# A decoder trunk on one core: v normed by VectorE, the bias product over 128 rows, and a finer opening

## The diff under test

- `v_nat` is normed by VectorE alone: 32 operations on one group each (scale and gain in one), two behind each of four units of gate_u's block 1 and three behind each of eight units of blocks 2 and 3. Before, VectorE multiplied by the scale in two passes over half of v, and GpSimd by the gain in two more.
- `bias_parts` has 128 rows instead of 2, cleared by VectorE at the start; the rows behind the first two stay zero. The bias product is over 128 rows. The bias is loaded after the mean of v, no longer after GpSimd's passes.
- The stream x is loaded in eight pieces of two tiles instead of four of four. The first two weight units are loaded, split and multiplied tile by tile. The other tiles of x are turned two at a time, behind units 0 to 5 of block 0.
- The squares of the stream all stand behind the splits of block 0 on ScalarE; the scale per row is spread (a small product) in block 1 instead of block 0; there are fewer filler products at the start (`keep_busy`); GpSimd's loads wait for the fourth used unit instead of for x, and take over two gain loads from ScalarE's queue.

```diff
--- before.py
+++ after.py
@@ -138,9 +138,9 @@
     mix_parts = place("mix_parts", [P, KT, 2, T], F32R, arena + 32 * KB)
     ws_t = place("ws_t", [P, G, P], F32, arena + 64 * KB)
     v_gain = place("v_gain", [P, D], F32, arena + 72 * KB)
-    bias_row = place("bias_row", [1, G, P], F32, arena + 72 * KB)
-
-    bias_parts = place("bias_parts", [2, G, P], F32R, arena + 56 * KB)
+    bias_row = place("bias_row", [1, G, P], F32, arena + 80 * KB)
+
+    bias_parts = place("bias_parts", [P, G, P], F32R, arena + 56 * KB)
     bias_low = place("bias_low", [1, G, P], F32R, arena + 48 * KB)
     v_square = place("v_square", [P, G, P], F32, arena + 80 * KB)
     ws_nat = place("ws_nat", [P, G, P], F32, arena + 32 * KB)
@@ -202,13 +202,17 @@
         def sem(name):
             return ctx.enter_context(nc.semaphore(name))
 
-        x_loaded = [sem(f"x_loaded{c}") for c in range(NB)]
+        x_loaded = [sem(f"x_loaded{c}") for c in range(KT // UK)]
+        first_loaded = [sem(f"first_loaded{u}") for u in range(2)]
+        first_hi = sem("first_hi")
+        first_split = sem("first_split")
         mix_gains_loaded = sem("mix_gains_loaded")
         gains_loaded = sem("gains_loaded")
         taps_loaded = sem("taps_loaded")
         spatial_loaded = sem("spatial_loaded")
         v_gain_loaded = sem("v_gain_loaded")
         bias_loaded = sem("bias_loaded")
+        bias_cleared = sem("bias_cleared")
         bias_hi = sem("bias_hi")
         bias_split = sem("bias_split")
         bias_ready = sem("bias_ready")
@@ -277,6 +281,11 @@
                 return (2, 7)[half]
             return 2 * h_ + half + (4 if ph is a_out else 0)
 
+        OPENING = 2
+
+
+        X_PIECES = [(UK * c, UK) for c in range(KT // UK)]
+
         def mixing_bank(g2):
 
             return (g2 + 4) % 8
@@ -336,7 +345,7 @@
 
         SCORES, SUMS, SOFTPLUS, SPLIT, WEIGHTS = 2, 5, 6, 7, 9
 
-        STREAM_BEFORE = [0, 2, 3, 4]
+        STREAM_BEFORE = {0: (0,), 1: (1,), 2: (2,), 3: (3,), 4: (4, 5), 5: (6,), 6: (7,)}
 
         V_UNITS = NB * v_in.units
 
@@ -363,19 +372,27 @@
         def _(sp):
             def load_stream(c):
 
-                sp.dma_start(h[:, :, c * BLK:(c + 1) * BLK], x[0, :, c * BLK:(c + 1) * BLK].rearrange(
+                first, tiles = X_PIECES[c]
+                cols = slice(first * P, (first + tiles) * P)
+                sp.dma_start(h[:, :, cols], x[0, :, cols].rearrange(
                     "(a p) d -> p a d", p=P)).then_inc(x_loaded[c], 16)
 
             def load_pair(ph, i, fresh=False):
                 for hb in range(2):
                     for u in range(ph.units):
                         k = hb * ph.units + u
-                        if fresh and k in STREAM_BEFORE:
-                            load_stream(STREAM_BEFORE.index(k))
+                        if fresh:
+                            for c in STREAM_BEFORE.get(k, ()):
+                                load_stream(c)
                         if not (fresh and k < RING):
 
                             sp.wait_ge(unit_split, i * (2 * ph.units) + (ph.first + k - RING + 1))
                         rows = ph.w[u * UK * P:(u + 1) * UK * P, bass.ds(ph.column(i, hb), BLK)]
+                        if fresh and k < OPENING:
+
+                            sp.dma_start(raw[:, k, 0, :], rows[0:P, :]).then_inc(first_loaded[k], 16)
+                            sp.dma_start(raw[:, k, 1, :], rows[P:2 * P, :]).then_inc(raw_loaded[k], 16)
+                            continue
                         sp.dma_start(raw[:, k % RING, :, :],
                                      rows.rearrange("(k p) n -> p k n", p=P)).then_inc(raw_loaded[k % RING], 16)
 
@@ -419,7 +436,7 @@
                 pool.dma_start(post_gain[:, :], POST_GAIN[s].unsqueeze(0).to_broadcast([P, D])
                                ).then_inc(post_gain_loaded, 16)
 
-            pool.wait_ge(x_loaded[NB - 1], 16)
+            pool.wait_ge(unit_used, RING)
             pool.dma_start(ws_nat[:, :, :], a_w_spatial[0].rearrange("g t s -> t g s")).then_inc(spatial_loaded, 16)
             for layer in range(2):
                 row = layer * (TAPS + 1)
@@ -427,6 +444,9 @@
                                ).then_inc(taps_loaded, 16)
                 pool.dma_start(conv_rows[0:2 * FT, row + TAPS, :], ffn_conv_b[layer].rearrange("(f p) -> f p", p=P)
                                ).then_inc(taps_loaded, 16)
+            pool.dma_start(gain_rows[2 * KT:4 * KT, :], pre_ffn_g.rearrange("l (k p) -> (l k) p", p=P)
+                           ).then_inc(gains_loaded, 16)
+            pool.dma_start(gain_rows[4 * KT:5 * KT, :], kv_norm_g.rearrange("(k p) -> k p", p=P)).then_inc(gains_loaded, 16)
             pool.dma_start(v_gain[:, :], a_v_norm_g[0:1, :].to_broadcast([P, D])).then_inc(v_gain_loaded, 16)
             pre_rsqrt(0)
             pool.wait_ge(spatial_loaded, 16)
@@ -436,14 +456,7 @@
 
             rsqrt(v_scale[:, :, :].rearrange("p a g -> p (a g)"), v_mean[:, :, :].rearrange("p a g -> p (a g)"),
                   NH * G, v_step, v_step, 5)
-            for half in range(NH):
-
-                pool.wait_ge(v_step, 7 + half)
-                if half == 0:
-                    pool.wait_ge(v_gain_loaded, 16)
-                vh = v_nat[:, half, :, :].rearrange("p g d -> p (g d)")
-                pool.tensor_tensor(vh, vh, v_gain[:, :], ALU.mult).then_inc(v_normed, 1)
-            pool.wait_ge(v_normed, NH)
+            pool.wait_ge(v_step, 4)
             pool.dma_start(bias_row[:, :, :], a_b_spatial).then_inc(bias_loaded, 16)
             pool.wait_ge(bias_split, 1)
             pool.dma_start(bias_parts[1:2, :, :], bias_low[:, :, :]).then_inc(bias_ready, 16)
@@ -513,7 +526,9 @@
                         act.wait_ge(h_new[half], NB * (t - 1) + c + 1)
                     act.wait_ge(squared, NH * NB * t)
                 else:
-                    act.wait_ge(x_loaded[c], 16)
+                    for piece, (first, tiles) in enumerate(X_PIECES):
+                        if first // TB == c:
+                            act.wait_ge(x_loaded[piece], 16)
                 if t + c:
                     act.wait_ge(pre_squared, NB * t + c)
                 for half in range(NH):
@@ -554,9 +569,6 @@
             act.dma_start(gain_rows[0:2 * KT, :], pre_mix_g.rearrange("l (k p) -> (l k) p", p=P)
                           ).then_inc(mix_gains_loaded, 16)
             act.preload_act_table_set("gelu_apprx_tanh_and_others")
-            act.dma_start(gain_rows[2 * KT:4 * KT, :], pre_ffn_g.rearrange("l (k p) -> (l k) p", p=P)
-                          ).then_inc(gains_loaded, 16)
-            act.dma_start(gain_rows[4 * KT:5 * KT, :], kv_norm_g.rearrange("(k p) -> k p", p=P)).then_inc(gains_loaded, 16)
             def turn_and_split(t, ph):
                 slot_keep(t, (0,))
                 units(ph.first, 2, 3)
@@ -586,21 +598,26 @@
                 slot_keep(t, (10,))
 
 
+            def opening_high(u, kk):
+                act.wait_ge(raw_loaded[u] if kk else first_loaded[u], 16)
+                act.copy(w_hi[:, u, kk, :], raw[:, u, kk, :]).then_inc(unit_hi if kk else first_hi, 1)
+
             act.wait_ge(gains_ready, 1)
-            x_high(0, range(0, 2))
-            units(0, 0, 1)
-            x_high(0, range(2, TB))
-            units(0, 1, 2)
-            square_stream(0, 0)
-            x_high(0, range(TB, 2 * TB))
+            x_high(0, (0,))
+            opening_high(0, 0)
+            x_high(0, (1,))
+            opening_high(0, 1)
+            x_high(0, (2,))
+            opening_high(1, 0)
+            x_high(0, (3,))
+            opening_high(1, 1)
             units(0, 2, 3)
-            square_stream(0, 1)
-            x_high(0, range(2 * TB, 3 * TB))
-            units(0, 3, RING + 2)
-            x_high(0, range(3 * TB, KT))
-            square_stream(0, 2)
-            square_stream(0, 3)
-            units(0, RING + 2, gate_v.units)
+            for u in range(2, gate_v.units):
+                x_high(0, range(UK * u, UK * u + UK))
+                if u + 1 < gate_v.units:
+                    units(0, u + 1, u + 2)
+            for c in range(NB):
+                square_stream(0, c)
 
 
             def gelu_v(b):
@@ -638,6 +655,7 @@
                     units(gate_u.unit(b), RING + 2, U)
                 if b == 2:
                     act.wait_ge(bias_loaded, 16)
+                    act.wait_ge(bias_cleared, 1)
                     act.copy(bias_parts[0:1, :, :], bias_row[:, :, :]).then_inc(bias_hi, 1)
 
 
@@ -941,26 +959,36 @@
                                              op0=ALU.mult, op1=ALU.subtract).then_inc(kv_ready, 1)
 
             link(dve.memset(conv_in[:, :, 0:PAD], 0.0))
+            dve.memset(bias_parts[:, :, :].bitcast(F32), 0.0).then_inc(bias_cleared, 1)
             dve.wait_ge(gains_turned, 1)
             dve.tensor_copy(gains[:, 0:2 * KT], ps[:, 3, 0:2 * KT]).then_inc(gains_ready, 1)
             dve.wait_ge(gains_ready, 1)
-            x_low(0, range(0, 2))
```

(119 more changed lines are left out.)

## The program it belongs to

```python
D_MODEL, SEQ, CHUNK, G_A, D_FF = 2048, 256, 128, 16, 5632    # DEPTH = 2: one layer A, one layer B

def chunked_gmlp(h, w_in, v_g, w_s, b_s, w_out):
    uv = jax.nn.gelu(h @ w_in)                               # 256x2048 @ 2048x4096
    u, v = jnp.split(uv, 2, axis=-1)
    v = rms_norm(v.reshape(B, S, G_A, GD_A), v_g.reshape(G_A, GD_A))   # per group of 128
    v = v.reshape(B, S // CHUNK, CHUNK, G_A, GD_A)
    w = w_s * causal[None]
    mixed = jnp.einsum('gts,bnsgd->bntgd', w, v) + b_s.T[None, None, :, :, None]
    return (u * mixed.reshape(B, S, D_A)) @ w_out

for layer in range(DEPTH):
    hn = rms_norm(h, pre_mix_g[layer])
    mix = chunked_gmlp(hn, ...)            # layer 0; layer 1 is stick-breaking attention
    h = h + rms_norm(mix, post_mix_g[layer])
    f = conv_ffn(rms_norm(h, pre_ffn_g[layer]), ...)
    h = h + rms_norm(f, post_ffn_g[layer])
```

## Baseline

| | |
|---|---|
| time, median of 3 runs (lowest to highest) | 2164.62 us (2163.86 to 2164.66) |
| the profiled execution: its own time, its span | 2163.7 us, 2161.4 us |
| TensorE matmuls busy | 2140.9 us (99% of the span) |
| VectorE, ScalarE, GpSimd busy | 1436.4, 1016.7, 43.9 us |
| first weight product starts | 10.28 us |
| unit 1 ends, on TensorE (start of the next turns) | 16.72 us |
| squares of the stream on ScalarE, 512 columns of both halves (start 16.00 in the chain) | 1.23 us |
| one w_lo unit on VectorE, one w_hi unit on ScalarE | 1233 ns, 1050 ns (mean) |

### Its profile

How to read it: one execution, slowest core, us unless ns; L and a number is a source line. 1 busy time by engine, 2 the same in 40 slices (tenths; PEclk the granted TensorE clock), 3 DMA queues, 4 the chain that set the end, 5 groups by cost and what they waited for, 6 DMA issues and landing times.

```text
span 2161.4 us, 32161 instructions
## 1 busy us (share of the span) xinstructions
PE 2140.9 (99%) x11319; PEld 1833.4 (85%) x11319; DVE 1436.4 (66%) x1726; ACT 1016.7 (47%) x1171; POOL 43.9 (2%) x56
## 2 busy tenths in 40 slices
PE   9999999999999999999999999999999999999998
PEld 7888888888888888888888888888888888888887
DVE  5485577777787775444765675577777878774444
ACT  5444464444444444433654574454444444444442
POOL 1030000000000000000000000000000000000000
PEclk9999999999999999999999999999999999999999
DMA  8555656666666666556466545556666666566554
GB/s 276 183 179 170 193 153 203 191 192 185 188 190 193 186 196 208 189 186 203 161 190 190 180 146 166 195 166 195 185 184 195 192 187 191 177 222 196 193 193 150
DMA packets 208237, 406.26 MB, mean 188 GB/s; under 512 B 12496, under 2 KB 12608, under 8 KB 207520
## 3 DMA queue, kind: packets, MB, share of 16 engines
q1 hardware_dynamic: 206784, 398.51, 59.2%
q0 software_dynamic: 1248, 6.67, 0.9%
q10 hardware_dynamic: 128, 0.04, 0.0%
HBM read 403.06 MB, written 2.10 MB: 187 GB/s over the span
## 4 chain that ended last, share of the span: by engine, by line
PE 96%; DVE 2%; ACT 1%; issue 1%; DMA 0%; POOL 0%; DVEq 0%; POOLq 0%; ACTq 0%
PE ps L1320 36%; PE ps L1323 18%; PE ps L1334 13%; PE ps L1335 13%; PE ps L1336 13%; PE ps L1287 1%; DVE w_lo L817 1%; PE ps L1290 1%; PE ps L1251 0%; PE ps L1473 0%; PE ps L1408 0%; PE ps L1540 0%; PE ps L1511 0%; ACT w_hi L484 0%; DVE x_parts L930 0%
## 5 line engine op out<-in xcount | busy, mean ns | idle before, releaser
L817 DVE TENSOR_TENSOR w_lo<-raw,w_hi 128x1024 fp32r<-128x1024 f32 x752 | 922.5, 1233 | 653.8 <-ACT w_hi L484 648.9
L484 ACT CAST w_hi<-raw 128x1024 fp32r<-128x1024 f32 x752 | 784.2, 1050 | 957.3 <-PE ps L1323 522.1
L1320 PE MATMUL ps<-x_parts,w_hi 128*128 128x512 f32 x3136 | 1088.3, 394 | 1.2 <-DVE w_lo L817 1.2
L1323 PE MATMUL ps<-x_parts,w_lo 128*128 128x256 f32 x3136 | 869.5, 277 | 0.0
L1320 PEld LDWEIGHTS ps<-x_parts,w_hi 128*128 128x128 f32 x3136 | 588.0, 187 | 138.0 <-issue 1.6
L1323 PEld LDWEIGHTS ps<-x_parts,w_lo 128*128 128x128 f32 x3136 | 589.1, 188 | 0.0
L1334 PE MATMUL ps<-w_hi,g_parts 128*128 128x512 f32 x704 | 274.0, 389 | 0.0
L1336 PE MATMUL ps<-w_hi,g_parts 128*128 128x512 f32 x704 | 273.9, 389 | 0.0
L1335 PE MATMUL ps<-w_lo,g_parts 128*128 128x512 f32 x704 | 273.9, 389 | 0.0
L1336 PEld LDWEIGHTS ps<-w_hi,g_parts 128*128 128x128 f32 x704 | 132.1, 188 | 27.5
L1334 PEld LDWEIGHTS ps<-w_hi,g_parts 128*128 128x128 f32 x704 | 132.1, 188 | 27.5
(11 more groups left out here) (161 smaller groups left out, 1719.1 us busy)
## 6 DMA issues: line engine op xcount, KB each, us to landing
raw<-in_ffn_w_up SPq DMA_DIRECT2D x352, 512.0 KB, 3.6
raw<-in_ffn_w_down SPq DMA_DIRECT2D x176, 512.0 KB, 4.6
raw<-in_a_w_in SPq DMA_DIRECT2D x64, 512.0 KB, 4.4
raw<-in_a_w_out SPq DMA_DIRECT2D x32, 512.0 KB, 4.7
raw<-in_b_w_q SPq DMA_DIRECT2D x32, 512.0 KB, 4.7
raw<-in_w_k SPq DMA_DIRECT2D x32, 512.0 KB, 4.7
raw<-in_w_v SPq DMA_DIRECT2D x32, 512.0 KB, 4.6
raw<-in_b_w_o SPq DMA_DIRECT2D x32, 512.0 KB, 4.4
```

The lines of the kernel that those rows point to most:

```text
L484: act.copy(w_hi[:, slot, :, :], raw[:, slot, :, :]).then_inc(unit_hi, 1)
L817: dve.tensor_tensor(w_lo[:, slot, :, :], raw[:, slot, :, :], w_hi[:, slot, :, :].bitcast(F32), ALU.subtract).then_inc(unit_split, 1)
L1320: pe.matmul(ps[:, bank + m, :], w_hi[:, slot, kk, m * P:(m + 1) * P], src[:, kt, :, :].rearrange("p a t -> p (a t)"), start=first, stop=False,
L1323: mm = pe.matmul(ps[:, bank + m, 0:T], w_lo[:, slot, kk, m * P:(m + 1) * P], src[:, kt, HI, :], start=False, stop=last, skip_group_check=True)
```

## On the chip

The edit hardly moved the run time (-0.24%).

| | before | after |
|---|---|---|
| time, median (lowest to highest), 12 runs each on one chip | 2165.1 us (2163.86 to 2165.7) | 2160.1 us (2158.43 to 2161.41) |
| the profiled execution: its own time, its span | 2163.7, 2161.4 us | 2159.99, 2157.9 us |
| first product of gate_v | 10.28 | 6.51 |
| first product of block 1 of gate_v | 38.08 | 36.01 |
| first transpose of ws_nat, behind block 1 | 59.85 | 59.94 |

The ratio of after to before is 0.9976, with a 95% interval of 0.9969 to 0.9983: the kernel became faster by 5.0 us, in the interval 3.7 to 6.7 us. The profiled execution of before was 1.4 us under its median, that of after was at its median, so the two traces differ by only 3.5 us. Behind the first product of a_out the two traces run alike: the span ends 3.5 us earlier, and that product starts 3.55 us earlier.

The account below looks back on a forecast made before the run. The prediction took TensorE, 99% busy, to bound the kernel. Minus 2.3 (opening), minus 1.2 (norm of v) and minus 2.1 (bias products) summed to minus 5.6, 2159.0 us; range 2156.3 to 2162.6.

Parts of the forecast that it names:

- the opening: Start of gate_v: first product near 6.1, block 1 at 35.1 instead of 37.9, row spread counted; net minus 2.3 us.
- the norm of v: In gate_u: VectorE passes beside GpSimd's cost TensorE 1.24 us; 32 small operations fit in VectorE's idle time; minus 1.2 us.
- the bias products: Mixing ahead of a_out: bias products over 128 rows save 0.27 us in each of eight groups; minus 2.1 us.
- The first seam: Mixing: from a bias product to the product behind it, 0.41 us with 2 rows, 0.31 expected with 128.
- The second: Mixing: eight mixing products ahead of the next bias product, 1.09 us with 2 rows, 0.92 expected with 128.
- the moved row spread: Block 1 of gate_v: the row spread, moved there from block 0, adds 0.5 us.
- The 14.0: Block 0 of gate_v: unit 1 ends near 14.0 instead of 16.7, with twelve products at about 0.47, the rest at 0.23.
- The trap of the opening: Ahead of block 1 of gate_v: four squares, 1.23 us each, stand together before its first cast; TensorE waits about 2.5 us.

## Looking back

### Why the prediction was right, and where its steps missed

The forecast was 2159.0 us, 5.6 less than before, and the change measured 5.0 less (2165.1 to 2160.1 us, ratio 0.9976, interval 0.9969 to 0.9983); measured a second time it was 6.7 less (2165.8 to 2159.1). The direction and the size held, but that the total came so near is in part luck. The forecast was made up of 2.3 us for the opening, 1.2 for the norm of v and 2.1 for the bias products. In the profiled executions these stretches gave 0.1 lost, 0.75 gained and 2.9 gained: one term was too small, one too large, and the one for the opening, in these traces, was not there at all, because of a mechanism that was not foreseen. The errors go in opposite directions.

**The main cause: the bias product over 128 rows.** The prediction took 2.1 us off for the seams between the 2-row bias products and the mixing products over 128 rows. The kernel before with this part alone changed measured 2162.0 us against 2165.0 on the same chip: 3.0 us, over half of the gain. In its trace the eight groups took 8.99 us instead of 11.91. Its span was only 2.2 us shorter, as the units behind the wait in gate_u ran at 2.83 us there and at 2.77 before; which pace the executions without a trace had is not known. The mechanism was right and the term was mis-sized. The first seam was priced well: from a bias product to the first mixing product it is now 0.31 us, as forecast, and was 0.42. The second was not: eight mixing products ahead of the next bias product took 1.09 us and were put at 0.92, by the last group, ahead of a weight product over 128 rows. They took 0.81 (203.42 to 204.23). That last group is still at 0.92 in the changed kernel (204.54 to 205.46), so it has a cost of its own, whose cause is not known, and was the wrong yardstick. Per group that makes 0.39 us instead of 0.27, and 2.9 instead of 2.1 for all eight. The Trainium skill says in "TensorEngine Tiling (Array Packing)", section "Key Properties", that changing the tiling mode, and not just the tile, drains TensorE. The trace would fit that: the 512 columns of the product are the same, its rows alone went from 2 to 128, and 0.1 us went at one side of it and 0.28 at the other. But whether a product over 2 rows is such a change of mode, and whether a drain is what costs, no run here shows.

**The norm of v.** The prediction took 1.2 us off for the one wait of TensorE in gate_u. It had a cause that the trace shows: one low part of 1.23 us took 5.17 while GpSimd multiplied v by its gain, and two more took 6.76 beside its second pass, up to 0.13 us before the wait ended. The wait did go, and the 32 new VectorE operations (0.35 us each, up to three a unit) cost TensorE nothing. But the term was too large. In the profiled execution of before, the 16 units ahead of the wait took 2.83 us each and the units behind it 2.77; without the wait all units take 2.83. Three traces price this: gate_u took 91.93 us where the wait stood and the units behind it took 2.83 (the kernel with the bias rows alone changed), 91.19 in the kernel before, and 90.53 with the norm alone changed. So the wait cost 1.40 us in full, the faster units had given 0.74 of it back, and 0.66 was left to gain. With this part alone the whole span was 0.4 us shorter and the median 0.8 us lower (2164.2 against 2165.0), which the runs do not tell from zero. The step that failed was to take the idle time as lost time, without looking at the pace of the products behind it.

**The opening.** The prediction put it at minus 2.3 us: first product near 6.1, unit 1 done at 14.0, block 0 at 32.6, block 1 at 35.1 because of the squares, 0.5 back for the moved row spread. The trace has 6.51, 13.98, 33.0 and 36.01. The 14.0 was hit by luck: its own terms (a start at 6.1, twelve products at 0.47, twelve at 0.23, two pairs of turns at 0.44) add up to 15.4. In the trace the start was 0.4 us later, but only the first six products were slow (2.44 us together); the other eighteen took 4.33. That this was the lower level of the clock is read from the distances alone: the profile's granted clock reads 1.00 from 3 to 9 us in both traces.

The trap of the opening was read rightly: the four squares, standing together on ScalarE ahead of block 1's first cast, kept TensorE idle for 2.99 us (2.5 forecast). They took 1.40 us each there (28.07 to 33.66), not the 1.23 that the forecast used. Moving the row spread into block 1 cost 0.46 us, as forecast: from the start of block 1 to the first transpose behind it the kernel before took 21.77 us, and the kernel with the squares spread, which had no slow clock, 22.23.

What was not foreseen is what came behind the idle time. The granted clock read 0.50 from 36 to 39 us, and the first eight products took 3.47 us instead of 8 x 0.23, which is 1.6 us more. The Trainium skill names these two levels, 1.2 and 2.4 GHz, in "TensorE: Matmul & The Clock Gate", section "Part 1: The HAM clock gate", and says that idleness brings the lower one; the trace agrees, with 0.50 read right behind 2.99 us without a product. With the squares spread over units 3 to 6 instead, and nothing else changed, idle time and slow clock both vanished: the first transpose behind block 1 started at 55.29 instead of 59.94, and the kernel took 2155.4 us. In the two profiled executions, before and after, the opening therefore gained nothing (59.85 and 59.94 at that same point, the first transpose behind block 1).

**What stays open: the opening's share in the median.** The kernel before with the two other parts measured 2161.3 us and the whole change 2159.1 on the same chip, which makes 2.2 us, near the 2.3 of the forecast; the ratios to the kernel before (0.9979 for the one; 0.9969 and 0.9976 for the other) make it 0.6 to 2.2. The old opening starts its fillers only when the first gains have landed, seen at 3.03 to 4.11 us, and the new one does not wait for them; by this other executions of the old one may be later than the profiled one was. In the trace with the landing at 4.11 the first transpose behind block 1 started at 60.58 us, 0.73 later than in the one with 3.05. That the executions without a trace land as late is only argued.

**The range.** The executions of the changed kernel spread over 3.0 us (2158.4 to 2161.4), those with the squares spread over 0.5 us (2155.0 to 2155.5). The stretch of slow clock had no fixed length: it ended at about 39.2 us in one trace and was still there at 41 in another, behind the same 3.0 us of idle time. The mean granted clock of the twelve executions points the same way: 0.997 in the slowest, 0.998 in three of the next four, 0.999 in the others. So the step that was not foreseen probably widened the outcome too; but the kernel before, without such an idle time, also spread over 1.8 us in twelve executions, so not all of the 3.0 is shown to come from it.

### What to carry to other kernels

Price a small product by the distance between starts on both sides of it, not by its own time: a product over 2 rows amid products over 128 cost 0.39 us more than the same product padded with zero rows to 128. When work is moved off a busy stretch, add up what then stands in one piece ahead of the next thing that the critical engine needs; four pieces that fitted one by one into ScalarE's idle time cost 4.65 us when they stood together, 5.6 us long. Count for a wait of some 3 us on TensorE also what it takes to get back to the high clock (1.7 us here in one trace, and 1.2 more in another). And look at the pace of the products behind a wait before its whole length is counted as lost.

### What the runs showed of the hardware that was not expected

The same sequence of products (512 and 256 columns in turn, 16 products a unit) ran at two steady paces at the high clock: 2.83 us a unit, or 2.77. In the kernel before, the faster pace began behind a wait of 1.24 us; with a wait of 0.71 us put ahead of gate_u all of its units but the first ran at 2.77, and gate_u took 88.9 us instead of 90.4. But with only the bias rows changed, the same wait of 1.24 us at the same place (152.51) was followed by units of 2.83. So a wait can switch the pace and does not always; what decides it is not known. All later phases of this sequence ran at 2.77 to 2.78 a unit but for their first units, in both kernels.
